# Opening of the first FFN: input scales in two parts, token transposes ahead, ada rows inside a granule

## The edit

`setup` multiplies only ada tiles 0, 2 and 3, which hold shift and scale of input chunks 0 to 2. Their loads stand first, then the first weight tile, then ada tiles 1, 4 and 5, then the second weight tile. The tokens are turned in front: five of eight chunks before the first ada tile's rows, three before the second's. In the first FFN a new norm makes input chunks 0 to 2, and TensorE multiplies tiles 1, 4 and 5 in front of and between the products of those chunks; the first three chunks of the second granule stand beside them, and the other five input chunks are scaled from the tiles' columns. GpSimd loads the next ada tile only when those three are multiplied, as one of them lies in its slot. Wherever ada tiles are multiplied beside an FFN, the rows of a tile move from behind their granule to the middle of the next one.

```diff
...
-            tiles = [slot_view(i, KD, ADA_COLS) for i in range(RING)] + [mem.take(KD, ADA_COLS) for _ in range(ADA_FIRST - RING)]
-            mod_rows, mod_sums = mem.take(ADA_COLS), mem.take(ADA_COLS // P, 32)
+            tiles = [slot_view(i, KD, ADA_COLS) for i in range(RING)] + [mem.take(KD, ADA_COLS)]
+            mod_rows, mod_sums = ada_copies[0], mem.take(ADA_COLS // P, 32)
             rows = mem.take(len(row_tiles), P)
             tokens = mem.take(2 * ST, D)
-            sq = mem.take(4, T2)
+            assert mem.at <= FirstNorm.REST_AT[0]
+            sq = Arena(FirstNorm.SUMS_AT).take(4, T2)
             w_ada = a["w_ada"][0].rearrange("(k p) c -> p k c", p=P)
             EARLY = 2
             early, late = ([p_ for p_ in pieces if (p_[1] < EARLY) == now] for now in (True, False))
             groups = EARLY + KD + len(row_tiles) - EARLY
             bank_of = lambda g: 4 + g % 3
-            SUM_AFTER, LATE_AFTER = 3, 4
             sq_of = lambda k: sq[:, 1 + (k - 1) % 3, :] if k else sq[:, 0, :]
-            TOKENS = {0: (0, 1, 2), 1: (3, 4, 5), 2: (6, 7)}
+            TOKENS = (5, KD)
             with stage() as block:
                 @block.sync
@@ -559,11 +561,17 @@
                     sp.dma_start(const[:, 0:2 * P], a["const"][:, 0:2 * P]).then_inc(first_loaded.sem, 16)
                     for v, t, r, m in early:
                         sp.dma_start(rows[r:r + m, t, :], v).then_inc(first_loaded.sem, 16)
-                    for i in range(ADA_FIRST):
-                        sp.dma_start(tiles[i], w_ada[:, :, i * ADA_COLS:(i + 1) * ADA_COLS]).then_inc(ada_ready[i].sem, 16)
-                    for i in range(RING):
-                        sp.wait_ge(ada_multiplied.sem, ada_multiplied.at(i + 1))
-                        load(sp, plan[first_key], i, i)
+                    def ada_load(i, to):
+                        sp.dma_start(to, w_ada[:, :, i * ADA_COLS:(i + 1) * ADA_COLS]).then_inc(ada_ready[i].sem, 16)
+                    for i, to in zip(FirstNorm.FIRST, tiles):
+                        ada_load(i, to)
+                    sp.wait_ge(ada_multiplied.sem, ada_multiplied.at(1))
+                    load(sp, plan[first_key], 0, 0)
+                    for i, to in zip(FirstNorm.REST, FirstNorm.rest_tiles):
+                        ada_load(i, to)
+                    sp.wait_ge(ada_multiplied.sem, ada_multiplied.at(2))
+                    load(sp, plan[first_key], 1, 1)
...
-                    pe.wait_ge(act_free.sem, act_free.at(8))
-                    for i in range(ADA_FIRST):
-                        pe.wait_ge(ada_ready[i].sem, ada_ready[i].at(16))
-                        ada_rows(pe, 0, tiles[i], i, i == 0, i == ADA_FIRST - 1).then_inc(ada_multiplied.sem, 1)
-                        for j in TOKENS.get(i, ()):
-                            g = EARLY + j
-                            if j == 0:
-                                pe.wait_ge(tokens_loaded.sem, tokens_loaded.at(16 * 2 * ST))
-                            turned(g)
-                            for t in range(2 * ST):
-                                last = pe.transpose(ps[:, bank_of(g), t * P:(t + 1) * P], tokens[:, t, j * P:(j + 1) * P], ident)
-                            last.then_inc(prod.sem, 1)
-                        if i == SUM_AFTER:
-                            pe.wait_ge(x_added.sem, x_added.at(KD - 1))
-                            pe.matmul(ps[:, 7, :], ones, sq_of(0), start=True, stop=True).then_inc(x_summed.sem, 1)
-                        if i == LATE_AFTER:
-                            pe.wait_ge(late_loaded.sem, late_loaded.at(16 * len(late)))
-                            for t in range(EARLY, len(row_tiles)):
-                                g, m = KD + t, row_tiles[t]
-                                turned(g)
-                                pe.transpose(ps[:, bank_of(g), 0:m], rows[0:m, t, :], ident[0:m, 0:m]).then_inc(prod.sem, 1)
+                    def tokens_turned(j):
+                        g = EARLY + j
+                        turned(g)
+                        for t in range(2 * ST):
+                            last = pe.transpose(ps[:, bank_of(g), t * P:(t + 1) * P], tokens[:, t, j * P:(j + 1) * P], ident)
+                        last.then_inc(prod.sem, 1)
+                    def tile_rows(n):
+                        pe.wait_ge(ada_ready[FirstNorm.FIRST[n]].sem, ada_ready[FirstNorm.FIRST[n]].at(16))
+                        pe.wait_ge(act_free.sem, act_free.at(8))
+                        ada_rows(pe, 0, tiles[n], n, n == 0, n == 2).then_inc(ada_multiplied.sem, 1)
+                    pe.wait_ge(tokens_loaded.sem, tokens_loaded.at(16 * 2 * ST))
+                    for j in range(TOKENS[0]):
+                        tokens_turned(j)
+                    tile_rows(0)
+                    for j in range(*TOKENS):
+                        tokens_turned(j)
+                    tile_rows(1)
+                    pe.wait_ge(x_added.sem, x_added.at(KD - 1))
+                    pe.matmul(ps[:, 7, :], ones, sq_of(0), start=True, stop=True).then_inc(x_summed.sem, 1)
+                    pe.wait_ge(late_loaded.sem, late_loaded.at(16 * len(late)))
+                    for t in range(EARLY, len(row_tiles)):
+                        g, m = KD + t, row_tiles[t]
+                        turned(g)
+                        pe.transpose(ps[:, bank_of(g), 0:m], rows[0:m, t, :], ident[0:m, 0:m]).then_inc(prod.sem, 1)
+                    tile_rows(2)
...
-                    ada_take(dve, mod_sums, 0, ADA_FIRST).then_inc(ada_taken.sem, 1)
+                    FirstNorm.take(dve, mod_sums, FirstNorm.FIRST).then_inc(ada_taken.sem, 1)
...
-                    act.wait_ge(ada_multiplied.sem, ada_multiplied.at(ADA_FIRST))
+                    act.wait_ge(ada_multiplied.sem, ada_multiplied.at(len(FirstNorm.FIRST)))
...
+        class FirstNorm(Norm):
+            FIRST, REST = (0, 2, 3), (1, 4, 5)
+            BEFORE = 3
+            REST_AT = (2 * KD * T2, 2 * KD * T2 + KD * ADA_COLS, ADA.start)
+            SUMS_AT = REST_AT[1] + KD * ADA_COLS
+            ROW_BANK, COLUMN_BANK = 6, 7
+            rest_tiles = [Arena(at).take(KD, ADA_COLS) for at in REST_AT]
+            rest_rows = ada_copies[0]
+            rest_sums = Arena(SUMS_AT).take(ADA_COLS // P, 32)
+            def __init__(self):
+                super().__init__(T2, lambda k, s: pre_scale[:, k, s:s + 1], lambda k, s: mod[:, 0, k, s:s + 1], None, 4)
+            @staticmethod
+            def take(dve, of, tiles):
+                for r, n in ((0, 1), (1, 2)):
+                    ins = ada_take(dve, of[:, :, 2 * r:2 * (r + n)], tiles[r] * (ADA_COLS // P), n)
+                    if r == 0:
+                        ins.then_inc(rest_taken.sem, 1)
+                return ins
+            def make_scales(self, dve, chunks, n):
+                dve.tensor_scalar(pre_scale[:, chunks, :], mod[:, 0, KD + chunks.start:KD + chunks.stop, :], 1.0, None, ALU.add).then_inc(gains.sem, 1)
+                dve.wait_ge(gains.sem, gains.at(2 * n + 1))
+                g = col("norm_g", chunks.start, chunks.stop - chunks.start)
+                dve.tensor_tensor(pre_scale[:, chunks, :], pre_scale[:, chunks, :],
+                                  g.unsqueeze(2).broadcast_to([P, chunks.stop - chunks.start, 2]), ALU.mult).then_inc(gains.sem, 1)
+            def rest_multiplied(self, pe, n):
+                i = self.REST[n]
+                pe.wait_ge(ada_ready[i].sem, ada_ready[i].at(16))
+                ada_rows(pe, self.ROW_BANK, self.rest_tiles[n], n, n == 0, n == 2).then_inc(rest_rows_made.sem, 1)
+            def tensor(self, pe):
+                self.rest_multiplied(pe, 0)
+            def products(self, pe, chunk, ada):
+                for kk in range(self.BEFORE):
+                    self.input_ready(pe, kk)
+                    chunk(0, kk)
+                    if kk == 0:
+                        self.rest_multiplied(pe, 1)
+                self.rest_multiplied(pe, 2)
+                chunk(1, 0)
+                pe.wait_ge(rest_copied.sem, rest_copied.at(1))
+                ada_columns(pe, self.COLUMN_BANK, self.rest_rows).then_inc(rest_turned.sem, 1)
+                chunk(1, 1)
+                chunk(1, 2)
+                for kk in range(self.BEFORE, KD):
+                    self.input_ready(pe, kk)
+                    last = chunk(0, kk)
+                    if kk == 5:
+                        chunk(1, 3)
+                last.then_inc(prod.sem, 1)
+                for kk in range(4, KD):
+                    if kk == 6:
+                        ada.rows(pe, 0)
+                    last = chunk(1, kk)
+                last.then_inc(prod.sem, 1)
+            def high(self, act, k):
+                act.wait_ge(u_made.sem, u_made.at(2 * (k + 1)))
+                act.activation(uh[:, k, :], self.made[:, k, :], ACT.Copy).then_inc(u_high.sem, 1)
+            def scalar(self, act, high_of):
+                high_of(0)
```

(65 more changed lines are left out.)

## The computation

```python
def pre(h, m, i, gi):       # m[j]: 1024 columns; 0 is the shift, 1 the scale
    return rms_norm(h, norm_g[gi]) * (1 + m[i + 1]) + m[i]

h = post(h, swiglu(pre(h, m, 0, 0), ffn_wi[0], ffn_wo[0]), m, 0, 1, 0.5)   # the same for the context tokens
```

## Baseline

| what | value |
|---|---|
| time, median of 3 runs | 2792.55 us (2791.62 to 2794.26) |
| the profiled execution, its span | 2794.35 us, 2792.6 us |
| TensorE (PE) busy, weight loads (PEld) | 2635.6 us (94%), 2260.7 us (81%) |
| VectorE (DVE) busy, ScalarE (ACT) busy | 1553.3 us (56%), 1186.5 us (42%) |
| mean granted TensorE clock | 0.97 |
| ada tiles of the first stage (loaded by SyncE) | 6 of 1536 KB, median 12.6 us (two) and 16.6 us (four) from issue to landing |
| weight tiles of the first FFN | 11 of 2 x 1024 KB |
| the ada rows' (L763) idle time for a fold | 7.7 us in two waits, the longest 6.2 us |
| the ada rows of the first FFN | 21 tiles, 84 + 84 matmul records |
| first FFN's products (L492 to L494), 42 to 322 us | 352 of each of three, 141.4 + 138.5 + 138.5 us |

### One profiled run, no edit

How to read it: one execution, slowest core, us unless ns; L and a number is a source line. 1 busy time by engine, 2 the same in 40 slices (tenths; PEclk the granted TensorE clock), 3 DMA queues, 4 the chain that set the end, 5 groups by cost and what they waited for, 6 DMA issues and landing times. The chain is left out here.

```text
span 2792.6 us, 38972 instructions
## 1 busy us (share of the span) xinstructions
PE 2635.6 (94%) x16100; PEld 2260.7 (81%) x16100; DVE 1553.3 (56%) x2168; ACT 1186.5 (42%) x1635; POOL 111.4 (4%) x174
## 2 busy tenths in 40 slices
PE   5999999999999998999999989989977899898999
PEld 2777786876677786888886889989966899888998
DVE  5777536454777634322336564457555576565674
ACT  4222226444422224322226455444555565453664
POOL 1111300000011000000200000000000000000000
PEclk8999999999999999999999999999998999898999
DMA  8666532212566523133322234544411455331453
GB/s 291 212 217 219 170 82 85 61 61 83 162 218 221 183 91 103 64 102 109 115 88 79 62 120 161 177 160 155 173 40 48 135 180 181 122 138 61 158 174 120
DMA packets 248076, 375.50 MB, mean 134 GB/s; under 512 B 9820, under 2 KB 188568, under 8 KB 247936
## 3 DMA queue, kind: packets, MB, share of 16 engines
q1 hardware_dynamic: 228592, 300.56, 32.1%
q0 software_dynamic: 18768, 70.85, 8.3%
q10 hardware_dynamic: 576, 2.10, 0.2%
HBM read 372.34 MB, written 1.16 MB: 134 GB/s over the span
## 5 line engine op out<-in xcount | busy, mean ns | idle before, releaser
L492 PE MATMUL ps<-uh,wh 128*128 128x256 f32 (+1 forms) x4128 | 1386.4, 336 | 58.1 <-DVE ul L881 37.9
L493 PE MATMUL ps<-ul,wh 128*128 128x256 f32 (+1 forms) x4128 | 1370.3, 332 | 0.0
L494 PE MATMUL ps<-uh,wl 128*128 128x256 f32 (+1 forms) x4128 | 1369.2, 332 | 0.0
L492 PEld LDWEIGHTS ps<-uh,wh 128*128 128x128 f32 x4128 | 796.0, 193 | 171.3 <-issue 54.6
L494 PEld LDWEIGHTS ps<-uh,wl 128*128 128x128 f32 x4128 | 796.1, 193 | 71.7
L493 PEld LDWEIGHTS ps<-ul,wh 128*128 128x128 f32 x4128 | 796.9, 193 | 68.5 <-issue 0.7
L483 DVE TENSOR_TENSOR wl<-ring,wh 128x2048 fp32r<-128x2048 f32 x210 | 477.4, 2274 | 603.5 <-ACT wh L478 501.6
L478 ACT ACTIVATE wh<-ring 128x2048 fp32r<-128x2048 f32 x156 | 298.4, 1914 | 728.0 <-PE ps L494 724.9
L1098 DVE TENSOR_TENSOR wl<-ring,wh 128x2048 fp32r<-128x2048 f32 x66 | 151.3, 2293 | 306.6 <-ACT uh L1116 281.7
L1095 ACT ACTIVATE wh<-ring 128x2048 fp32r<-128x2048 f32 x66 | 126.4, 1915 | 335.7 <-PE ps L494 335.7
L747 DVE SCALAR_TENSOR_TENSOR arena<-arena,act_c 128x384 f32<-128x384 f32 x420 | 225.7, 611 | 0.0
(11 more groups left out here) (361 smaller groups left out, 2206.8 us busy)
## 6 DMA issues: line engine op xcount, KB each, us to landing
ring<-in_ffn_wi_dram SPq DMA_DIRECT2D x88, 1024.0 KB, 7.5
arena<-in_w_ada_dram POOLq DMA_DIRECT2D x84, 768.0 KB, 4.9
ring<-in_ffn_w_up_dram SPq DMA_DIRECT2D x44, 1024.0 KB, 7.0
ring<-in_ffn_wo_dram SPq DMA_DIRECT2D x20, 2048.0 KB, 7.7
ring<-in_ab_w_in_dram SPq DMA_DIRECT2D x13, 2048.0 KB, 7.6
ring<-in_ffn_w_down_dram SPq DMA_DIRECT2D x10, 2048.0 KB, 7.7
ring<-in_c_w_in_dram SPq DMA_DIRECT2D x6, 2048.0 KB, 8.0
ring<-in_w_in_dram SPq DMA_DIRECT2D x20, 512.0 KB, 5.9
```

The lines of the kernel that those rows point to most:

```text
L492: pe.matmul(to, sh, mh, start=start and n == 0, stop=False)
L493: pe.matmul(to, sh, ml, start=False, stop=False)
L494: mm = pe.matmul(to, sl, mh, start=False, stop=stop and last)
```

## On the chip

Run time stayed within half a per cent, down by 0.25%.

The changed kernel took 2786.36 us (median of 20 runs, 2779.36 to 2789.67), the kernel before 2792.56 us (20 runs, 2791.59 to 2796.08). The ratio is 0.9975, with a 95% interval of 0.9968 to 0.9981: about 7 us faster by the ratio, 6.2 us by the medians and by the spans of the two profiled executions (2792.6 and 2786.4 us).

What follows compares the result with a forecast made beforehand. TensorE was taken to bound the kernel almost throughout, except its first 83 us; the third granule starting 14 to 16 us earlier, plus perhaps 1 us in the second FFN, gave 2776.5 us, range 2771 to 2784.

Steps and rivals of the forecast that it cites:

- The step that failed: Opening: first weight tile lands 12.6 us earlier, about 30 us, three-tile ada chain ends then too, first product near 35.5 us.
- Arrivals and the later chain: First FFN: ada tiles 1, 4, 5 land near 33, 38, 42 us; 9 us from the last to input chunk 3.
- The first fold: First FFN: VectorE folds the stage's first ada tile earlier, near 57 to 63 us, so TensorE's 6.22 us wait nearly goes.
- The second FFN: The second FFN with ada rows may give another 1 us.
- Rows in mid-granule should cost nothing: Granules with ada rows: folds take 5.4 us and the weight split 2.3 us of nearly 12 us per granule.
- The strongest case for slower: Mid-granule rows precede their fold's end: some 40 granules wait 0.6 us each, about 2801 us; chance of slower 0.04.

## Afterwards

### Why the prediction was wrong

The main cause of the measured outcome: the kernel became 6.2 us faster because the ada rows moved to mid-granule, which took away TensorE's 6.22 us wait for the first fold (VectorE's sum over row blocks of an ada tile) and the slow clock behind it. That move alone, on the kernel before, gave 2786.05 us; the whole change gave 2786.36. The two-part opening (three ada tiles instead of six in the first stage), meant in the prediction to bring most of 15 us, brought nothing (2793.80 us without the move of the rows, against 2793.48 for the kernel before beside it), because the end of the first stage waited 10 us for SyncE, which was still issuing the load of the second weight tile. With that load issued at the head of the next stage the kernel took 2780.45 us, inside the predicted range of 2771 to 2784: then the opening is worth 5.6 us on top of the rows' move.

- **The step that failed.** The prediction had the first product of the FFN start near 35.5 us, since the ada chain of three tiles and the first weight tile would both be done at about 30 us. The chain was done at 27.7 us. But the next stage began at 37.8 us: a stage ends when every engine has run its part, and SyncE's part ended with an issue that took from 29.51 to 37.38 us. The first product came at 43.42 us. The trace of the kernel before shows the same issue ending at 39.6 us, then hidden behind VectorE, which reached the stage's end at 41.6 us; shortening the ada chain by 14 us laid it bare. The prediction looked at when loads land and not at when the engine that issues them is free. The Trainium skill, "Perfetto Trace Analysis", section "DMA Instruction — HWDGE (DVE, Sync)", says that the profiled window of such an instruction is the issuing sequencer's own time, at whose end it is free for its next instruction, and not the movement of the data. The trace agrees: SyncE reached the stage's end at 37.4 us, right behind its 7.87 us window.
- **The 4.7 us that were left of it went into the FFN.** From the first product to the third granule the changed kernel took 31.76 us, the kernel with the rows moved alone 25.83 us. TensorE's busy time explains 4.5 us of the 5.9 (29.85 against 25.34 us): the rows of ada tiles 4 and 5 (3.0 us), the columns (0.5 us) and a stretch at the lower clock (0.50 granted from 61.00 to 63.00 us) stand there; the rest is idle time, above all 1.93 us for input chunk 3. The prediction had counted such work, about 32 us from the first product to the third granule; the error was in where the first product starts.
- **Arrivals and the later chain came out as forecast once the stage no longer waited.** With the load of the second weight tile issued in the next stage, ada tile 1 arrived at 33.46 us (33 forecast), TensorE waited for neither of the other two tiles, the first product came at 36.18 us and the third granule at 67.56 us (67 to 69 forecast). From the rows of the last tile to the product of input chunk 3 it took 8.1 us in the changed kernel (50.70 to 58.81; 9 estimated). One small term was missing from the sum: it counted the whole lead of the third granule as saved, though the rows of one more tile, 0.87 us, are still to be multiplied there.
- **The first fold: the right outcome for the wrong reason.** The prediction had TensorE's wait of 6.22 us for it go because VectorE would fold earlier, at 57 to 63 us. The multiply-adds of that fold ran at 64.65 to 70.03 us, later than before (62.11 to 67.48 us). The wait went because the rows moved behind more products: with the rows moved alone it was 0.51 us, with the opening alone TensorE still waited 1.17 and 3.29 us for the first two folds. The prediction had given that move no gain in the first FFN, so that the time fell at all was luck, measured by the prediction's own reasons. The second FFN gave 1.05 us (1 forecast).
- **"Rows in mid-granule should cost nothing"** was off by a little: the folds of the first FFN now wait 41 us in all for the second part of their tile, and TensorE waited for them three times in the two FFNs, 0.76, 0.69 and 0.16 us. The strongest case for slower, a wait of 0.6 us in each of some 40 granules, did not come.

### What to carry to other kernels

Before shortening the chain that ends a stage, list when each engine reaches the stage's end, the ones that only issue loads among them: the next latest is what the stage will wait for, and it may be close behind (here 1.9 us). A load that the next stage does not need at its start is better issued at the head of that stage than at the tail of this one, behind loads that are still on their way: that one move brought 2786.36 us down to 2780.45. An idle queue frees the stage's end too (31.5 us instead of 37.8), but the load then runs beside those that are needed first, and TensorE waited 8.49 and 2.47 us for two of them. A wait of TensorE can cost more than its length: behind the one of 6.22 us it lost another 2.3 us at the lower clock. And when one change holds several parts, time each alone: here the part that looked small made the whole gain.

### What the runs showed of the hardware

Issuing a load can take as long as moving it. Two DMAs of 1024 KB took SyncE 7.87 us to issue while ada tiles of 1536 KB that it had issued before were still on their way, and ScalarE 1.03 us on a queue that had carried nothing since the tokens. At 377 GB/s, the rate in that stretch, 2 x 1024 KB would move in 5.6 us, an estimate. The Trainium skill, "DMA: Bandwidth & Descriptors", section "Issuing engines are not separate DMA queues", says that starting DMAs on several engines saves only the sequencer's time to start them, usually small beside the transfer. Here SyncE's time was longer than the estimate for the transfer, so the measurement decides. That all run on the same 16 engines, as the section also says, agrees with the trace: with the load on ScalarE's queue TensorE waited for ada tile 4 until 42.97 us, and with the load in the next stage not at all.

TensorE's granted clock fell across a wait of 6.22 us: in the kernel before it was 1.00 from 55 to 61 us, ahead of that wait, and 0.50, the lower of its two levels, from 67.63 to 73.10 us, right behind it, and with the rows moved alone, behind a wait of 0.51 us, it was 1.00 from 67.43 to 73.79 us.

The 20 runs of the changed kernel spread over 10 us (2779.36 to 2789.67), those of the kernel before over 4.5 us. The two shortest, with spans of 2777.6 and 2777.8 us, had a mean granted TensorE clock of 0.976, the profiled one, with 2786.4 us, 0.970. The lead over the kernel before also moves in stages that the change does not touch: by some 2 us for the changed kernel (8.06 us near 1859 us, 6.04 near 2194 in the two profiled executions), and by 6.7 us with the rows put back behind their granules, whose profiled execution was 1.73 us behind at 1100.92 us and 5.0 us ahead at its end (spans of 2787.6 and 2792.6 us). So a difference of a few microseconds between two single executions says little here. What sets those steps is not shown.
